# First expert of a routed FFN: two of eight inner blocks multiplied with full-width stationary blocks

### What is the reference?

```python
def expert_choice_ffn(x, p):
    ...
    g, idx = lax.top_k(jnp.swapaxes(aff, 1, 2), cap)
    ...
    xs = x[bidx, idx]
    h = (jax.nn.silu(jnp.einsum('becd,edf->becf', xs, p['w_gate']))
         * jnp.einsum('becd,edf->becf', xs, p['w_up']))
    y = jnp.einsum('becf,efd->becd', h, p['w_down']) * g[..., None].astype(x.dtype)
    return jnp.zeros_like(x).at[bidx, idx].add(y)
```

### What does the change do?

In the first expert alone, blocks 2 and 5 of the eight are multiplied with one stationary block of 128 x 128 in place of two of 128 x 64. The other experts and blocks stay as they are.

```diff
-            def gate_up(s, j, r):
+            def gate_up(s, j, r, whole=()):
 
                 landed(r)
                 u = j % 2
...
                     for f in range(8):
                         opens = k == 0 and (f == 0 or (f == 6 and u == 0))
+                        if f in whole:
+                            last = pe.matmul(hidden_at(u, f), w[:, k % 4, f // 2, f % 2, :], xsT[s][:, k, :],
+                                             start=opens, stop=(k == KT - 1), skip_group_check=True)
+                            continue
                         for h in range(2):
...
             tokens_in(0)
             for j in range(8):
-                gate_up(0, j, j)
+                gate_up(0, j, j, whole=(2, 5))
```

### Where does the old version spend its time?

One profiled execution on the slowest core, in us unless ns is written; L12 is line 12 of the kernel. 1 busy time (PEld: TensorE's weight loads), 2 busy tenths in 40 slices (PEclk: granted clock), 3 DMA queues, 4 the chain that ended last, 5 costly groups with the idle time before them and its releaser, 6 DMA issues.

```text
span 2281.2 us, 59422 instructions
## 1 busy us (share of the span) xinstructions
PE 2156.1 (95%) x25462; PEld 1486.3 (65%) x25462; DVE 842.6 (37%) x2017; ACT 545.1 (24%) x1485; POOL 649.0 (28%) x684
## 2 busy tenths in 40 slices
PE   5999999999999999999998799999999999999988
PEld 3458888777776777644444676766666666666664
DVE  4125442366767767546536111111111111111101
ACT  3001111145544544434436100000000000000000
POOL 0244774156454555357734200000000000000000
PEclk9999999999999999999999899999999999999999
DMA  9942231344444453786732999999999999999996
GB/s 369 386 108 57 58 96 61 86 146 145 133 135 136 140 153 111 266 302 210 237 116 110 351 358 412 415 414 414 414 415 414 414 418 405 414 403 414 411 404 246
DMA packets 184212, 610.11 MB, mean 267 GB/s; under 512 B 16671, under 2 KB 93177, under 8 KB 156173
## 3 DMA queue, kind: packets, MB, share of 16 engines
q1 hardware_dynamic: 151672, 552.52, 62.7%
q10 hardware_dynamic: 30644, 43.31, 6.0%
q0 software_dynamic: 1632, 10.49, 2.3%
HBM read 587.07 MB, written 19.20 MB: 266 GB/s over the span
## 4 chain that ended last, share of the span: by engine, by line
PE 75%; DMA 18%; DVE 2%; issue 2%; ACT 1%; SPq 1%; ACTq 1%; DVEq 0%; POOL 0%; POOLq 0%
PE PS L2018 17%; PE PS L1668 14%; DMA work<-in_w_gate 13%; PE PS L1810 12%; PE PS L2032 9%; PE PS L1490 8%; PE PS L1432 3%; PE PS L1367 2%; DMA hT_<-in_w_gate 2%; PE PS L1662 2%; DMA mixT_<-in_w_gate 1%; PE PS L1394 1%; DMA work<-in_w_ada 1%; PE PS L1633 1%; PE PS L2058 1%
## 5 line engine op out<-in xcount | busy, mean ns | idle before, releaser
L2018 PEld LDWEIGHTS PS<-hT_,work 128*64 128x64 f32 x11904 | 426.9, 140 | 120.7 <-issue 68.4
L2018 PE MATMUL PS<-hT_,work 128*64 128x80 f32 x11904 | 442.9, 235 | 52.2 <-DMA work<-in_w_gate 25.2
L2832 POOL TENSOR_TENSOR work<-work 128x512 f32<-128x512 f32 x240 | 321.3, 1339 | 280.2 <-ACT work L1126 269.9
L1810 PE MATMUL PS<-work,mixT_ 128*128 128x512 f32 x640 | 282.4, 596 | 0.0
L2910 POOL DMA_INDIRECT out_y<-mixT_,work x15 | 21.5, 1434 | 811.3 <-DVE mixT_ L2708 811.3
L1343 ACT ACTIVATE hT_<-PS 128x480 f32<-128x480 f32 x16 | 9.1, 570 | 891.9 <-PE PS L2018 891.9
L1668 PE MATMUL PS<-hT_,work 128*128 128x320 f32 x768 | 221.5, 435 | 0.0
L1490 PE MATMUL PS<-work,hT_ 128*128 128x256 f32 x960 | 212.8, 381 | 1.0 <-DMA work<-in_w_in 1.0
L1810 PEld LDWEIGHTS PS<-work,mixT_ 128*128 128x128 f32 x640 | 119.1, 190 | 141.6 <-issue 141.6
L1126 ACT ACTIVATE work<-work,cT 128x512 f32<-128x512 f32 x256 | 174.7, 716 | 123.2 <-DMA work<-in_w_ada 56.3
L1490 PEld LDWEIGHTS PS<-work,hT_ 128*128 128x128 f32 x960 | 180.8, 190 | 26.2 <-DMA work<-in_w_in 1.4
(11 more groups left out here) (348 smaller groups left out, 2447.7 us busy)
## 6 DMA issues: line engine op xcount, KB each, us to landing
work<-in_w_gate SPq DMA_DIRECT2D x47, 2048.0 KB, 22.8
work<-in_w_up SPq DMA_DIRECT2D x46, 2048.0 KB, 27.9
work<-in_w_down SPq DMA_DIRECT2D x45, 2048.0 KB, 27.6
work<-in_w_in SPq DMA_DIRECT2D x80, 512.0 KB, 5.1
work<-in_w_ada SPq DMA_DIRECT2D x147, 256.0 KB, 2.7
work<-in_w_ada SPq DMA_DIRECT2D x16, 2048.0 KB, 16.5
work<-in_w_ada ACTq DMA_DIRECT2D x109, 256.0 KB, 3.2
mixT_<-in_w_up SPq DMA_DIRECT2D x10, 2048.0 KB, 27.4
```

Of the source, the lines that this page charges most:

```text
L1810: last = pe.matmul(bank(tt), mix_at(k)[:, tt * P:(tt + 1) * P], w_out_ring[(2 * n + k // 8) % 3][:, k % 8, :], start=(k == 0), stop=(k == ...
L2018: last = pe.matmul(hidden_at(u, f)[64 * h:64 * h + 64, :], w[:, k % 4, f // 2, f % 2, 64 * h:64 * h + 64], xsT[s][:, k, :], start=opens, s ...
L2832: TT_(acc_ctx[p % 3], acc_ctx[p % 3], prod[i % 2], ALU.add).then_inc(s_padd, 1)
```

### How fast was the old version?

| | before |
|---|---|
| time of the profiled execution | 2283.09 us |
| its span in the trace | 2281.2 us |
| matmuls busy | 2156.1 us (95%), 25,462 instructions |
| weight loads busy | 1486.3 us (65%), 25,462 instructions |
| inner layer (line 2018) | 16,384 matmul instructions, 1262.5 to 2245.3 us |
| first expert's inner layer | 1262.5 to about 1312.9 us |
| share of the chain that ended last | TensorE 75%, DMA 18%, issue 2% |

### What was predicted before the run?

Instruction transfers were taken to bound TensorE in the first expert; one transfer fewer gives at most 6.5 us, less a little for longer fetch and first pauses: 5.7 us, so 2277.0 us, range 2274.5 to 2283.0.

### Faster or slower?

New time over old: 1.0255, so slower.

The change makes the kernel slower: 2343.05 us (median of four, 2340.15 to 2344.48) against 2283.11 us before (median of four, 2281.93 to 2287.06), a ratio of 1.0255 with a 95% interval of 1.0243 to 1.0267. In the profiled execution the span grows from 2281.2 to 2338.3 us, by 57.1 us.

The account below looks back on a forecast made before the run.

Parts of the forecast that it names:

- TensorE's 4.65 us per piece stay under the 5.7 us: First expert: TensorE's work per piece stays below the new instruction transfer time of about 5.7 us, so the gain stays.
- The kernel is short of instructions there: First expert: TensorE idles 1.82 us per 256 instructions awaiting the next transfer; one transfer fewer gives at most 6.5 us.
- A full block costs no more than two halves, 73 ns per instruction: First expert: a whole block does the columns of two halves, so it was charged their time, 73 ns per instruction.
- What happens in the first expert reaches the end: Weight stream starved there, 339 GB/s against 413 later; pieces freed earlier are fetched earlier, and later experts move forward.
- The way to the other side: First expert: whole-block load and matmul in sequence, 258 ns per instruction, 7.6 us per piece, about 2293 us; slower's chance 0.06.

### Why was the prediction wrong?

The main cause of the measured outcome is TensorE's clock: with the change it stayed at 1.2 GHz for the whole inner layer of the first expert, 105.7 us where the kernel before needed 50.4. The evidence is one run of the same change with 64 idle-time matmuls ahead of it, which started the stage with the clock at 2.4 GHz: there the same eight pieces ran at 2.4 GHz to the end, the stage took 61.8 us, and the kernel 2296.4 us in place of 2343.05. A second run agrees: with the mixed pieces from the third on, when the clock was up, it stayed up, and the kernel took 2294.3 us. So 44 of the 55 us that the stage lost are the low clock. The other 11 are the net price of the new blocks at the full clock, for the 9.8 us of pauses that the stage had before are gone.

In the prediction's own sum the step that failed is that TensorE's 4.65 us per piece stay under the 5.7 us allowed for bringing the piece's instructions. TensorE needed 13.2 us per piece at the clock it got, and 7.7 us at the full clock.

Point by point:

- *The kernel is short of instructions there.* The prediction read the pauses of 1.82 us per 256 instructions as waits for the next transfer. The trace of the kernel before bears this out closely: in the first expert's inner layer seven pauses of 0.18 to 2.19 us lie 256 TensorE instructions apart, and each ends 1.3 to 1.5 us after the end of a transfer of the instruction queue (one ends at 1284.51 us, and the matmuls resume at 1285.78). With the full blocks put last in each piece TensorE ran 224 instructions in 5.52 us without a pause, 40.6 per us, near the 39.4 of the kernel before. No run changed the transfers alone, so the cause of the pauses rests on this timing.
- *A full block costs no more than two halves, 73 ns per instruction.* This step failed first. With all blocks full width an instruction took 213 ns at 1.2 GHz. At 2.4 GHz sixteen full instructions in a row took 2.04 us (with the full blocks put last in each piece) and four took 0.63 us (with the two full blocks of a step put next to each other), so each further one took 118 ns. In the same two runs 96 half instructions took 3.48 us and 24 took 0.98 us, 35 ns each or 70 ns for the two halves. So eight full blocks cost 0.8 us more per piece than their halves.
- *Which rate was at hand.* The prediction took the columns as the price of a full block. In the kernel before, blocks of 128 x 128 that multiply only two columns already ran at about 0.1 us each at 2.4 GHz, in the timeline of its matmuls: 65.34 - 64.53 = 0.81 us for eight, and from the second on they start 112 ns apart.

```profile
64.53 0.95 PE L1412 MATMUL PS<-sel,work 128*128 128x2 f32 x8
65.34 4.54 PE L1432 MATMUL PS<-work,hT_ 128*128 128x512 f32 x10
```

  Two columns do not explain 112 ns where two halves of 80 columns take 70 ns, so the likely reading is that this is the pace of the load, and that at 118 ns it does not hide behind 80 moving columns either. With all blocks full width the weight loads were busy for 108.00 of 108.00 us. The Trainium skill, page "TensorE: Matmul & The Clock Gate", section "LDWEIGHTS (loading the stationary operand)", prices a load at 1.2 columns per ns, 107 ns for 128. The traces show 112 and 118 ns at 2.4 GHz, near that price, and 213 ns at 1.2 GHz, twice it; the measurement decides.
- *The change of width had no term.* At 2.4 GHz a contraction step took 1.38 us with the full blocks last in each piece, 1.61 us with the two full blocks adjacent and 1.92 us with them apart as in the change. These have 0.25, 1 and 2 round trips from halves to full blocks and back, so one costs 0.31 us, and the eight of a piece 2.5 us. At 1.2 GHz it costs (3.29 - 2.88) = 0.41 us, from the change and the kernel with the full blocks adjacent. The Trainium skill, page "TensorEngine Tiling (Array Packing)", section "Key Properties", says that changing the tiling mode drains the engine. The traces agree that the change costs, with these numbers, and no run shows how much of it is a drain and how much a load that could not be placed ahead.
- *The clock had no term.* It is the largest part of the miss. The prediction had the granted clock of 0.93 in the stretch from 1262 to 1316 us before it, and charged TensorE's time per piece at the full clock. That the stage began at 0.50, and came up at 1266.1 us under an unbroken run of halves, was not asked of the trace.
- *What happens in the first expert reaches the end.* For a delay this held: the second expert began 56.7 us late and the span grew by 57.1 us. For a gain it stays open. With the full blocks last, the second expert began 2.9 us earlier in the traces (1311.69 against 1314.58), the last inner piece only 0.3 us earlier (2240.59 against 2240.87), while the medians of all runs differ by 2.2 us (ratio 0.9989, 0.9979 to 0.9999).
- *The way to the other side.* The prediction's slower case, a load and a matmul one after the other at 258 ns, gave 7.6 us per piece and 2293 us. That is close to the 7.7 us and 2296.4 us that the change costs with the clock up, but by luck: a full-width instruction took 118 ns there and not 258, and the changes of width made up the rest. The 67 ns that it added to the 191 ns of a load stand in no row, and it too assumed the full clock.

What stays open is which property of the stream keeps the clock low. Of the streams that began at 1.2 GHz, halves alone and the two full blocks adjacent left it; the alternating mix and full blocks alone did not, in 104 and 108 us, though the profile shows TensorE 100% busy in both. No run isolates what sets these two apart.

### What carries over to other kernels?

Fewer instructions are no gain when each takes longer than what it replaces: before joining two narrow stationary blocks, price the pace of the wide block at the moving width, from a row of the trace with few columns, and every change of block width in the loop. Ask what clock the stretch begins at, not only its mean: the stream here held 2.4 GHz when it began there, and never reached it when it began at 1.2 GHz. Where such a stage follows idle time, a few us of matmuls in that idle time are a cheap test of it. Putting all blocks of one width together keeps the changes few; here it brought the kernel back to 2282.5 us.

### What did the runs show of the hardware?

- TensorE can be busy without a gap and stay at 1.2 GHz: 104 us with the change, 108 us with all blocks full width. With the change, the halves of the second expert began at 1371 us, and the clock read 0.50 up to 1375 us, 0.77 from there to 1380 us and 1.00 after.
- The same mixed stream held 2.4 GHz for 61 us once it began there, so the state at the start decided between 13.2 and 7.7 us per piece.
- A 128 x 128 stationary block of 32-bit floats with 80 moving columns took 118 ns per instruction at 2.4 GHz and 213 ns at 1.2 GHz. A 128 x 64 one took 35 ns per instruction at 2.4 GHz: two of them start 7 ns apart, and the next two 69 ns after the first.
- A round trip between 64 and 128 wide stationary blocks cost 0.31 us at 2.4 GHz and 0.41 us at 1.2 GHz.
- In the first expert of the kernel before, TensorE paused every 256 instructions, and resumed 1.3 to 1.5 us after the end of a transfer of its instruction queue.
